# Six late modulation pieces in the buffers of the second expert's weights

**Profile.** One profiled execution on the slowest core, in us unless ns is written; L12 is line 12 of the kernel. 1 busy time (PEld: TensorE's weight loads), 2 busy tenths in 40 slices (PEclk: granted clock), 3 DMA queues, 4 the chain that ended last, 5 costly groups with the idle time before them and its releaser, 6 DMA issues.

```text
span 1167.1 us, 14701 instructions
## 1 busy us (share of the span) xinstructions
PE 1033.5 (89%) x5476; PEld 566.2 (49%) x5477; DVE 367.6 (31%) x780; ACT 239.6 (21%) x462; POOL 115.4 (10%) x185
## 2 busy tenths in 40 slices
PE   5999999888997889998789879996978998999783
PEld 1344554444454665554444445553446654654441
DVE  4623300546646310000001574477261001000018
ACT  1320100101504001110001241893140111011112
POOL 5030600030000020000000230000000001000120
PEclk9999999988998899999999989998979999999997
DMA  9989670456745397999999662212083999999993
GB/s 332 393 248 335 216 237 0 163 174 261 259 174 221 148 357 251 402 408 414 413 413 413 283 253 72 72 72 72 1 331 144 370 401 410 412 369 401 412 416 125
DMA packets 118747, 316.56 MB, mean 271 GB/s; under 512 B 8649, under 2 KB 9834, under 8 KB 112476
## 3 DMA queue, kind: packets, MB, share of 16 engines
q1 hardware_dynamic: 105584, 286.32, 64.2%
q0 software_dynamic: 10336, 27.44, 7.2%
q10 hardware_dynamic: 2764, 1.92, 0.6%
HBM read 300.35 MB, written 15.31 MB: 270 GB/s over the span
## 4 chain that ended last, share of the span: by engine, by line
PE 67%; DMA 11%; DVE 7%; ACT 5%; SPq 4%; issue 3%; DVEq 2%; POOL 0%; ACTq 0%; POOLq 0%
PE ps L521 22%; PE ps L769 19%; PE ps L680 7%; PE ps L801 7%; PE ps L750 6%; DMA W<-in_moe_w_up 5%; DMA W<-in_ada_w 2%; SPq L330 2%; PE ps L551 2%; PE ps L538 2%; DMA mods<-in_ada_w 2%; SPq L335 1%; DMA W<-y_rows,row_i 1%; ACT hT L1131 1%; DMA y_rows<-hT 1%
## 5 line engine op out<-in xcount | busy, mean ns | idle before, releaser
L521 PE MATMUL ps<-hT,W 128*128 128x384 f32 (+1 forms) x596 | 197.8, 491 | 3.0 <-ACT hT L1131 3.0
L769 PE MATMUL ps<-W,hT 128*64 128x256 f32 x1280 | 147.0, 390 | 15.1 <-DMA W<-in_moe_w_up 13.7
L521 PEld LDWEIGHTS ps<-hT,W 128*128 128x128 f32 x596 | 112.4, 190 | 87.5 <-issue 9.6
L769 PE MATMUL ps<-W,mods 128*64 128x256 f32 x1152 | 132.8, 391 | 17.3 <-DMA W<-in_moe_w_up 13.8
L1630 DVE TENSOR_TENSOR mods<-mods,ps 128x256 f32<-128x256 f32 x38 | 15.6, 420 | 387.8 <-ACT mods L1188 387.6
L801 PE MATMUL ps<-W,mods 128*64 128x512 f32 x608 | 136.3, 593 | 0.0
L769 PEld LDWEIGHTS ps<-W,hT 128*64 128x64 f32 x1280 | 94.0, 141 | 64.2 <-issue 22.7
L769 PEld LDWEIGHTS ps<-W,mods 128*64 128x64 f32 x1152 | 84.1, 141 | 62.3 <-issue 25.1
L680 PE MATMUL ps<-W,hT 128*128 128x512 f32 x192 | 87.3, 613 | 10.7 <-DVE hT L1875 9.6
L801 PEld LDWEIGHTS ps<-W,mods 128*64 128x64 f32 x608 | 43.1, 137 | 75.4 <-issue 71.9
L750 PE MATMUL ps<-E,h 128*128 128x256 f32 x288 | 68.1, 396 | 7.4 <-DVE E L1559 5.0
(11 more groups left out here) (288 smaller groups left out, 955.3 us busy)
## 6 DMA issues: line engine op xcount, KB each, us to landing
W<-in_moe_w_gate SPq DMA_DIRECT2D x32, 2048.0 KB, 13.6
W<-in_moe_w_up SPq DMA_DIRECT2D x32, 2048.0 KB, 15.7
W<-in_moe_w_down SPq DMA_DIRECT2D x32, 2048.0 KB, 16.0
mods<-in_ada_w SPq DMA_DIRECT2D x30, 1024.0 KB, 5.0
W<-in_ada_w SPq DMA_DIRECT2D x18, 1024.0 KB, 10.1
W<-in_a_in_w SPq DMA_DIRECT2D x6, 2048.0 KB, 13.0
W<-in_c_in_w SPq DMA_DIRECT2D x4, 2048.0 KB, 8.4
y_rows<-hT POOLq DMA_DIRECT2D x44, 128.0 KB, 5.3
```

The source lines that it names most:

```text
L521: last = nc.tensor.matmul(out, a, b, start=(i == 0), stop=(i == len(pairs) - 1))
L769: last = nc.tensor.matmul(ps[64 * fh:64 * fh + 64, B_GU[r], col:col + 256], tok[:, k // 4, k % 4, :], w[:, k, 256 * fh:256 * fh + 256], st ...
```

**Old kernel.**

| what | value |
|---|---|
| time, median of three runs | 1168.93 us (1168.3 to 1169.14) |
| the profiled execution: own time, span | 1168.69 us, 1167.1 us |
| mean granted TensorE clock | 0.956 |
| TensorE busy | 1033.5 us (89%) |
| VectorE, ScalarE, GpSimd busy | 367.6, 239.6, 115.4 us |
| DMA | 316.56 MB, mean 271 GB/s |

**Computes.**

```python
def modulation(cond, l):
    m = jax.nn.silu(cond) @ ada_w[l] + ada_b[l]
    return [t[:, None, :] for t in jnp.split(m, 6, axis=-1)]
...
for l in range(DEPTH):
    sh1, sc1, g1, sh2, sc2, g2 = modulation(cond, l)
    h = rmsnorm(x, norm_g[l, 0]) * (1 + sc1) + sh1
    ...                      # mixer: out
    x = x + g1 * out
    h = rmsnorm(x, norm_g[l, 1]) * (1 + sc2) + sh2
    x = x + g2 * moe(h, router_w, router_b, moe_w_gate[l], moe_w_up[l], moe_w_down[l])
```

**Patch.** Pieces 18 to 23 of layer 1's modulation are no longer used among the attention's value products and the output projection. Pieces 18 to 21 are loaded to the second expert's up and down buffers and used in `transposes(1)`, two in place of two `keep_clock` matmuls and two behind the last transposes; pieces 22 and 23 are used in `moe(0)` ahead of the position matmuls, and the `keep_clock` behind these has one matmul instead of three, in both layers. The second expert's up load waits for pieces 18 to 21. The layer-1 pieces from number 5 on are used one place later than before. Two pieces of layer 0 are used ahead of the filters. The 16 bias loads are issued after the layer-0 modulation and cache loads and after 12 tiles of the input projection, instead of after its first tile.

```diff
@@ -164,6 +164,8 @@
 
 
         ada_w1 = [mods_t[:, 6144 * b:6144 * b + 2048] for b in range(2)]
+        ada_late = [W[:, 16384 + 2048 * b:18432 + 2048 * b] for b in range(4)]
+        LATE = 18
         mrow1 = c0_t[:, 0:1536].rearrange("p (b n) -> p b n", b=3)
         gt1 = c0_t[:, 1536:2048]
         z_sb = mods_t[0:EMB, 8448:8448 + T]
@@ -305,9 +307,17 @@
 
                 for p in pieces:
                     b, k = divmod(p, KD)
-                    if p >= 2:
+                    if p >= LATE + 4:
+                        sp.wait_ge(s["ada_mm"], 3 * KD + p - 5)
+                    elif p >= 2:
                         sp.wait_ge(s["ada_mm"], 3 * KD + p - 1)
                     sp.dma_start(ada_w1[p % 2], io["ada_w"][1, k * P:(k + 1) * P, 2048 * b:2048 * b + 2048]).then_inc(ada_ld[p % 2], 16)
+
+            def ada1_late():
+
+                for i in range(4):
+                    b, k = divmod(LATE + i, KD)
+                    sp.dma_start(ada_late[i], io["ada_w"][1, k * P:(k + 1) * P, 2048 * b:2048 * b + 2048]).then_inc(ada_ld[2], 16)
 
             def in_blocks(l, blocks, src, order, sems, mm, per):
                 for i in blocks:
@@ -326,6 +336,8 @@
                     e = i * 2 + (NE * l + b)
                     sp.wait_ge(g_used[b], i + (NBODY * l + 1))
                     sp.dma_start(wg[b], wg_d[e]).then_inc(gu_ld[b], 16)
+                    if l == 0 and b == 1:
+                        sp.wait_ge(s["ada_mm"], 3 * KD + LATE + 4)
                     sp.wait_ge(gu_used[b], i + (NBODY * l + 1))
                     sp.dma_start(wu[b], wu_d[e]).then_inc(gu_ld[b], 16)
 
@@ -359,11 +371,14 @@
             sp.dma_start(idft_p, io["k_idft_p"].rearrange("(k p) f -> p k f", p=P)).then_inc(s["tables_ld"], 16)
             in_blocks(0, range(2, 6), w_in, IN_ORDER, in_ld, s["in_mm"], PER0)
             sp.wait_ge(s["tok_mm"], 6)
-            ada1(range(0, 10))
+            ada1(range(0, 9))
             sp.wait_ge(s["inv_mm"], 7)
-            for k, pieces in ((1, range(10, 15)), (0, range(15, 24))):
+            for k, pieces in ((1, range(9, 15)), (0, range(15, LATE))):
                 sp.dma_start(wout[:, 4 * k:4 * k + 4, :], w_aout[:, 4 * k:4 * k + 4, :]).then_inc(s[f"out_ld{k}"], 16)
                 ada1(pieces)
+            sp.wait_ge(s["pt_mm"], 14)
+            ada1_late()
+            ada1(range(LATE + 4, 24))
             experts(0)
             sp.wait_ge(gu_used[0], NBODY + 1)
             sp.wait_ge(s["w_free"], 1)
@@ -437,21 +452,20 @@
             gp.memset(zero_src, 0.0).then_inc(s["mrow_z"], 1)
 
             pool.wait_ge(s["mrow_z"], 2)
-            pool.wait_ge(s["in_mm"], 1)
-            rpb = io["na_rpb"]
-            for up in range(2):
-                for hh in range(H):
-
-                    off = hh * RPB_R * RPB_C + (WIN_ROWS - 4 - up) * RPB_C + WIN_COLS - GRID_W
-                    src = bass.AP(tensor=rpb.tensor, offset=off, ap=[[1, GRID_W], [RPB_C, 7], [1, GRID_W]])
-                    pool.dma_start(bias[64 * up:64 * up + 64, hh], src).then_inc(s["bias_ld"], 16)
-
             pool.wait_ge(s["ada_row"], 3)
             mod_store(0, mrow)
             mod_load(0)
             column_rows(0)
             pool.dma_start(ck.rearrange("p (h d) -> p h d", h=H), io["cache_k"][0, 0].rearrange("h t d -> t h d")).then_inc(s["cache_ld"], 16)
             pool.dma_start(cv.rearrange("p (h d) -> p h d", h=H), io["cache_v"][0, 0].rearrange("h t d -> t h d")).then_inc(s["cache_ld"], 16)
+            pool.wait_ge(s["in_mm"], 12)
+            rpb = io["na_rpb"]
+            for up in range(2):
+                for hh in range(H):
+
+                    off = hh * RPB_R * RPB_C + (WIN_ROWS - 4 - up) * RPB_C + WIN_COLS - GRID_W
+                    src = bass.AP(tensor=rpb.tensor, offset=off, ap=[[1, GRID_W], [RPB_C, 7], [1, GRID_W]])
+                    pool.dma_start(bias[64 * up:64 * up + 64, hh], src).then_inc(s["bias_ld"], 16)
             pool.wait_ge(s["bias_ld"], 16 * 16)
             for hh in range(H):
                 b3 = bias[:, hh]
@@ -545,10 +559,15 @@
                     b, k = divmod(p, KD)
                     if p == 2 * KD:
                         pe.wait_ge(s["ada_row"], 4)
-                    pe.wait_ge(ada_ld[p % 2], 16 * (3 * KD // NR + p // 2 + 1))
+                    if LATE <= p < LATE + 4:
+                        pe.wait_ge(ada_ld[2], 16 * (3 * KD // NR + 4))
+                        buf = ada_late[p - LATE]
+                    else:
+                        pe.wait_ge(ada_ld[p % 2], 16 * (3 * KD // NR + p // 2 + 1 - 2 * (p >= LATE)))
+                        buf = ada_w1[p % 2]
                     lhs = scT[:, :].rearrange("p (c k) -> p k c", c=2)[:, k, :]
                     for j in range(4):
-                        last = nc.tensor.matmul(ps[32 * j:32 * j + 2, 7 - b % 2, :], lhs, ada_w1[p % 2][:, j * 512:(j + 1) * 512],
+                        last = nc.tensor.matmul(ps[32 * j:32 * j + 2, 7 - b % 2, :], lhs, buf[:, j * 512:(j + 1) * 512],
                                                 start=(k == 0), stop=(k == KD - 1))
                     last.then_inc(s["ada_mm"], 1)
 
@@ -589,13 +608,15 @@
             pe.wait_ge(s["params_ld"], 8 * 16)
             nc.tensor.transpose(ps[:, 7, 0:48], rows_h, ident[0:48, 0:48])
             nc.tensor.transpose(ps[:, 7, 64:168], rows_r, ident[0:104, 0:104]).then_inc(s["par_tr"], 1)
+            ada0(range(2, 4))
             pe.wait_ge(s["net_sin"], 2)
             pe.wait_ge(s["filt_ld"], 48)
             pe.wait_ge(s["pad_z"], 2)
             pe.wait_ge(s["par_ev"], 2)
             for c in range(TC):
                 filters(c)
-                ada0([2 + c])
+                if c == 1:
+                    ada0([4])
             pe.wait_ge(s["tables_ld"], 2 * 16)
             for i in range(6):
                 spectra(range(2 * i, 2 * i + 2))
@@ -651,7 +672,11 @@
                 if i:
                     if i < 3:
                         pe.wait_ge(s["modt_ev"], 2)
-                    keep_clock(3 if i % 2 else 5, 7 if i == 3 else 6)
+                    if i == 1:
+                        ada1(range(LATE, LATE + 2))
+                        keep_clock(1, 6)
+                    else:
+                        keep_clock(3 if i % 2 else 5, 7 if i == 3 else 6)
                 bank = TBANK[i % 2]
                 src = z0 if i == 0 else h
                 for c in range(TC):
@@ -661,6 +686,8 @@
                             last = nc.tensor.transpose(ps[:, bank[2 * c + half], k * P:(k + 1) * P],
                                                        src[:, c, (4 * half + k) * P:(4 * half + k + 1) * P], ident)
                         last.then_inc(s["tr_mm"], 1)
+                    if i == 1 and c == 2:
+                        ada1(range(LATE + 2, LATE + 4))
                     if i % 2 and c == 2:
                         router(i, 0, 2)
                     if i == 0 and c < 2:
@@ -684,12 +711,14 @@
             def moe(l):
                 pe.wait_ge(s["rt_sig"], l + 1)
                 q = layer_s[l]
+                if l == 0:
+                    ada1(range(LATE + 4, 24))
 
                 pe.wait_ge(s["rt_gates"], l + 1)
                 pe.wait_ge(s["h_rows"], 3 * (l + 1))
                 mm(ps[:, 3, 0:64], [(ones, t1pad[:, 32:96]), (ones, t1pad[:, 16:80]), (ones, t1pad[:, 0:64]),
                                     (tri, t1pad[:, 48:112])]).then_inc(s["pos_mm"], 1)
-                keep_clock(3, 1)
+                keep_clock(1, 1)
                 pe.wait_ge(s["pos_ready"], l + 1)
                 with pe.If(pe.value_load(counts[0:1, 2 * NE:2 * NE + 1]) > 2 * CAP):
                     with pe.Fori(0, NBODY) as i:
@@ -930,7 +959,7 @@
                             pairs = [(dft_s[:, k, col:col + 128], hy_tok[:, 1 + k, 0, :]) for k in range(2)]
                         mm(ps[:, 3 * a + c, :], pairs).then_inc(s["u_mm"], 1)
                 if n == 1:
-                    ada1(range(3, 6))
+                    ada1(range(3, 5))
                     pe.wait_ge(s["spec_y"], 6)
                 if n == 0:
                     for c in range(TC):
@@ -951,8 +980,8 @@
                         mm(ps[:, m, LP:T], [(prod[:, a, 1 + k, ch], idft_s[:, 2 * a + k, :])
                                             for a in range(2) for k in range(2)]).then_inc(s["inv_mm"], 1)
                         if m == 1:
-                            ada1([6])
-            ada1([7])
+                            ada1([5])
+            ada1([6])
             pe.wait_ge(s["inv_ev"], 7)
 
             for hh in range(H):
@@ -961,7 +990,7 @@
                 for q in range(3):
                     t = 3 * hh + q
                     if t % 6 == 5:
-                        ada1([8 + t // 6])
+                        ada1([7 + t // 6])
                     if t >= 6:
                         pe.wait_ge(s["sc_ev"], t - 5)
                     lhs = qkT[rows, hh // 2, q * P:(q + 1) * P]
@@ -978,15 +1007,15 @@
```

(20 more changed lines are left out.)

**Predicted.** The prediction took TensorE to bound the kernel up to the first expert. Its terms, 6.0 + 2.0 + 2.4 + 1.4 - 1.0 - 0.8 = 10.0 us off 1168.93, gave about 1159 us, range 1152.5 to 1164.

**Effect.** Change in run time: -1.0%.

The changed kernel takes 1156.93 us (median of four runs, 1156.06 to 1157.16) beside 1168.62 us for the kernel before: a ratio of 0.9899, 95% interval 0.9882 to 0.9916, which is 9.8 to 13.8 us faster, 11.7 us by the medians. The forecast was 1159 us. The span of the trace goes from 1167.1 to 1155.4 us; 316.56 MB are moved in both.

A forecast was written before the change was run, and what follows sets the result against it.

The forecast's parts named there:

- bound by TensorE up to the first expert: Up to the first expert TensorE idles only in short gaps; time won there should reach the end.
- Six pieces and a shorter wait in the attention stretch: Attention and output projection: six modulation pieces leave, 6.0 us, and a wait gets shorter, 2 us.
- the shortened wait: One piece fewer ahead of the wait for the spectra product, where TensorE idled 4.07 us: 2 us, an estimate.
- The 16 bias loads, issued later: Input projection: moved to an emptier stretch, they end two waits of 1.74 and 0.67 us, a gain of 2.4 us.
- Two layer-0 pieces ahead of the filters: Ahead of the filters: they go into a gap of 1.41 us; 1.4 of their 2.1 us counted as gain.
- The step that failed: Chain ahead of the first expert: pieces fill gaps; costs of 1.0 us for overrun and 0.8 us for fewer clock-keeping matmuls.
- Two pieces in place of two clock-keeping matmuls: Chain ahead of the first expert: the exchange was to be about even in time.
- the last two pieces: In the 2.87 us gap ahead of the position matmuls: nearly twice as long at the lower clock, overrunning about 1 us.
- the clock-keeping matmuls taken out: Two fewer ahead of each layer's gather: may cost 0.8 us in all, an estimate.
- A cost of 1.8 us: Chain and gathers: the overrun of 1.0 us and the 0.8 us for fewer clock-keeping matmuls.
- The strongest way to the other side: Both gathers: clock stays low, 8.4 us more per layer, time about 1175 us; chance of slower 0.04.
- the late loads have time: Loads for the moved pieces: they have over 30 us, so they should land before use.

**Why the forecast came out near: an account of its steps.**

The main cause of the 11.7 us: modulation pieces that TensorE did inside the attention and the output projection, where it is the limit, are now done where it waits for VectorE and ScalarE. With that move alone the kernel took 1160.0 us beside 1167.39 us, a ratio of 0.9934, 7.7 us by the ratio; with the other two parts alone (two layer-0 pieces ahead of the filters, the bias loads later) 1163.41 beside 1167.86 us, a ratio of 0.9958, 4.9 us. Together they make the 11.8 us of the whole within their intervals.

- That the kernel is bound by TensorE up to the first expert, and that what comes behind starts earlier by what is won, held: layer 0's first expert starts 14.7 us earlier. From there to the last matmuls it takes 744 to 748 us in seven kernels, with the change and without. That spread is larger than what any small term here could show, and its cause stayed open: with the two clock-keeping matmuls of layer 1 put back this stretch still took 746.3 us (the kernel 1156.39 us, ratio 0.9890 beside 0.9899).
- Six pieces and a shorter wait in the attention stretch were put at 8.0 us. From the token transposes to the second norm's transposes it takes 154.1 to 154.5 us in three kernels with the pieces in the attention, and 146.8 to 148.7 us in four with the pieces moved: 6.5 us by the means. The term was sized too large, and most of that in the shortened wait. In the attention, behind the wait for the load queued after the first output weights (it ends at 268.83 us now, at 276.92 us before), the kernels with the pieces moved take 4.8 us less to the second norm's transposes: five pieces at the 0.97 us from one start to the next. A row's 1.04 us counts the tail that overlaps the next row. Up to that wait, counted from the token transposes, the sixth piece and the shortened wait together bring 1.7 us by the means, where 3.0 us were put: this next wait ends only 0.6 to 2.9 us sooner.
- The 16 bias loads, issued later, were put at 2.4 us, the two waits of TensorE for modulation loads beside them. The input projection goes from 138.8 to 136.0 us, 2.8 us. With the bias loads alone put back it takes 137.9 us: 1.9 us belong to them, and 0.9 us to the two earlier pieces, which let the loads run ahead.
- Two layer-0 pieces ahead of the filters were put at 1.4 us. Up to the input projection three kernels without this take 53.8 to 55.2 us, five with it 52.4 to 54.7 us: 0.8 us by the means, no more than the scatter, as the slow matmuls at the start end at a different point in each execution (the first eight instructions of the filters took 6.71, 5.29 and 5.40 us in the three without). With the 0.9 us above it is 1.7 us.
- The step that failed is the chain in front of the first expert. Two pieces in place of two clock-keeping matmuls were to be about even, and are: 2.99 us from their start to the transposes, before and now. But the last two pieces were to run at the lower clock, nearly twice as long, and to overrun by 1 us, and the clock-keeping matmuls taken out were to cost 0.8 us in both layers. The rows show the reverse: the two take 1.90 us, at a granted clock of 1.00, and the position matmuls come only 2.3 us behind them, when VectorE lets them. The gain stands from the router to the positions (11.8 us before, 10.7 now) and from there to the gather (9.5 and 8.7), where the clock had been low. The chain takes 38.2 to 38.8 us in four kernels with the pieces in it, where the position matmuls always ran at the full clock (1.1 us), and 40.3, 39.6 and 39.5 us in three with the old gaps, one of which does not compute the six pieces at all. A cost of 1.8 us was forecast; it is a gain of 1.3 us. The clock of before, 0.66, was taken as given, though the pieces fill the gaps that it came with.
- The strongest way to the other side, both gathers at the lower clock for 8.4 us each, did not come: the gathers take 12.55 us in the changed kernel's layer 0 and 12.56 us in layer 1, 12.29 us before. In three more kernels with one clock-keeping matmul ahead of layer 0's gather it takes 12.0 to 12.2 us, so no cost of the two left out is seen there.
- That the late loads have time held: no piece in the chain waits for its load; the idle time ahead of them is 0.79 us, for VectorE, or none.

So the total came out 2 us from the forecast because one term too large, 8.0 for 6.5 us, stood against one of the wrong sign, -1.8 for +1.3 us; that the two offset each other in part was luck. The measured terms are 6.5 + 2.8 + 0.8 + 1.3 = 11.4 us.

**What to carry to other kernels.**

Look for gaps in which the limiting engine waits for others, and fill them with work of that engine that is not needed yet; buffers of a later stage that are still empty can hold its data. Work put in such a gap takes the place of matmuls that only keep the clock up, so price it at the clock that it will itself keep, not at the one of the trace with the gap. And when several terms add up to a good total, check each: two errors may have cancelled.

**What the runs showed of the hardware.**

- The clock of TensorE does not fall in the same place in two executions. In the kernel before the granted clock was 0.66 behind the router, from 369 to 380 us; with the same gap (2.26 us) in the kernel without the six pieces it was 1.00 through the transposes back, and the positions behind them ran at the lower clock (1.94 us). With clock-keeping matmuls in that gap the positions were slow again (1.94 us), and the time of the whole shows no gain (ratio 0.9994, 0.998 to 1.0008). By the Trainium skill, "TensorE: Matmul & The Clock Gate", section "HAM oscillation — how this bites in real kernels", waits between bursts of matmuls bring the lower clock back, so that the next burst starts slowly; the traces agree in that the slow matmuls come behind gaps, but not behind every gap.
- Loads with short rows slowed loads with long rows beside them. The 1 MB modulation loads of the input projection's start took 11.0 to 16.0 us from issue to landing beside the 16 bias loads of 112 KB, 4.8 to 8.3 us without them, and 10.3 to 15.1 us with the bias loads alone put back. The bias loads themselves took 11.1 us at the median and up to 19.9 us there, 7.5 and at most 8.0 us in their later place.
